# RMSNorm statistics of layers 1 to 3: squares in fp32, added over channel tiles on GpSimd, and two matmuls per 512 tokens in place of eight

## Chip, cores and metric

The kernel runs on the eight cores of one Trainium2 chip, one sequence of the batch to each core, with no traffic between them. The metric is the device time in microseconds (us) of the slowest core.

## What is computed

A decoder trunk of four layers over x of shape (8, 2048, 1024). Each layer starts with an RMSNorm over the 1024 channels, which is the part that the change touches:

```
def rmsnorm(x, g):
    y = xf * lax.rsqrt(jnp.mean(xf * xf, axis=-1, keepdims=True) + EPS)
    return (y * g.astype(jnp.float32)).astype(x.dtype)
...
for layer in range(DEPTH):
    h = rmsnorm(x, g_norm[layer])
    proj = h @ w_in[layer]          # u, v, gates, q, k, v of attention
    ...                             # spatial gating and dilated attention
    merged = g_a * (y_a @ w_proj_a[layer]) + g_b * (y_b @ w_proj_b[layer])
    x = x + merged @ w_out[layer]
return rmsnorm(x, g_final)
```

## The kernel before

x stays in SBUF as fp32, transposed: channels on the partitions in 8 tiles `ct` of 128, 2048 tokens along the row in 4 blocks `s` of 512. The mean over channels is a sum over partitions and over the 8 tiles: ScalarE writes the squares of each 128x512 tile as bf16 (`squares`, buffers `SQ`), and TensorE multiplies each by a 128x128 matrix of ones, 8 matmuls accumulated in one PSUM bank (`stats`). VectorE scales the sum (`variance`, L846), ScalarE takes Ln and Exp for the reciprocal root (`rstd`), and VectorE writes the normalised bf16 tile `HT` (`norm`, L863, 8 instructions a block).

Each engine has its own program, in an order written out by hand, and runs it strictly in that order with semaphore waits. At the end of a layer the order on TensorE is: the output projection of blocks 0 and 1 (`out_rows(0, j)`, j = 0 to 3, each of 4 groups of 8 matmuls), `out_rows(1, 0)` for blocks 2 and 3, statistics of blocks 0 and 1, `out_rows(1, 1)` to `out_rows(1, 3)`, two groups of the next layer's attention values (`v_rows(l+1, 0, 2)`, 16 matmuls of 256 columns each), statistics of blocks 2 and 3, and the other 30 groups of values. After a group of the output projection VectorE adds it from PSUM to x (L837), which frees its bank, and ScalarE squares the new tile. VectorE does `norm` of block 0 after `out_rows(1, 1)` and of block 1 after `out_rows(1, 2)`.

GpSimd issues nothing but the weight DMAs (L1168): 208 chunks of 128x8x256, 52 a layer, through four buffers. It waits for the TensorE group that frees the buffer of a chunk, then issues the next. The chunk that follows `out_rows(0, j)` or `out_rows(1, j)` is therefore issued when that call's last group is done.

Of the kernel before, what the change touches and what calls it, by code (L numbers as in the profile page):

```python
# [14 lines left out]
NL = 4  # L15
# [14 lines left out]
class Mem:  # L30


    def __init__(self, nc):
        self.arena = nc.alloc_sbuf_tensor("arena", [128, 212480 // 2], BF16)
        self.top = 0
        self.XT = self.new([8, S], F32)
        self.HT = self.new([8, S], BF16)
        vy = self.top
        self.VY = self.new([8, S], BF16)
        self.VN = self.VY.rearrange("p g (c f) -> p g c f", c=16)  # L40
        r = self.top
        self.top += 40 * 1024
        self.QT = [self.at(r + i * 4096, [S], BF16) for i in range(2)]
        self.KT = [self.at(r + 8192 + i * 4096, [S], BF16) for i in range(2)]
        self.VL0 = self.at(r + 16384, [16, 192], BF16)
        self.VL1 = self.at(r + 22528, [16, 192], BF16)
        self.VL2 = self.at(r + 28672, [8, 192], BF16)
        self.EXPD = [self.at(r + 31744 + i * 2304, [TABLE], F32) for i in range(2)]
        self.M = self.at(r, [8, S], BF16)


        self.W = [self.new([8, WCOLS], BF16) for _ in range(NSLOT)]
        self.GN = self.new([NL * 8], F32)
        self.GF = self.at(self.top - 256, [8], F32)
        self.TRI = self.new([128], F32)
        self.DIST = self.new([TABLE], F16)
        self.MULT = self.new([TABLE], BF16)
        self.ONES = self.new([128], BF16)
        t = self.top
        self.SQ = [[self.at(vy + (i * 8 + ct) * 1024, [512], BF16) for ct in range(8)] for i in range(2)]  # L60
        self.RSTD = [self.at(vy + 16384 + i * 2048, [512], F32) for i in range(4)]
        self.VST = [self.at(t + i * 1536, [4, 192], BF16) for i in range(6)]
        self.PT = [self.at(t + i * 2048, [2, 512], BF16) for i in range(NPT)]
        self.DD = [self.at(o, [512], F32) for o in (t + 12288, r + 38912)]
        self.MK = [self.at(t + 14336 + i * 2304, [2, TABLE], BF16) for i in range(2)]
        self.RAW = [self.at(o, [512], F32) for o in (r, r + 2048, r + 8192, r + 10240, r + 31744, r + 33792, r + 35840, t + 14336)]
        self.WSM = self.at(t + 10752, [8, 128], BF16)
        self.BSR = self.at(t + 12800, [8, 128], F32)
        self.T1 = [self.at(t + i * 1024, [512], BF16) for i in range(4)]
        self.GG = [self.at(t + i * 2048, [512], F32) for i in range(4)]  # L70
        self.SSQ = self.at(t + 8192, [2, 16], F32)
        self.JUNK = self.at(t + 8704, [512], BF16)
        self.UU = [self.at(t + i * 4096, [S], BF16) for i in range(2)]
        self.SGT = [self.at(t + 8704 + i * 1024, [512], BF16) for i in range(2)]
        self.GVB = self.at(r + 32768, [1024], F32)
        self.WST = self.at(r + 36864, [8, 128], F32)
# [120 lines left out]
    return chunks  # L197


class Values:  # L200


# [14 lines left out]
def tensor_program(eng, m, ps, sem, v, n_chunks):  # L217
    state = dict(chunk=0)

    def begin(key, *banks):  # L220

        for need in sorted({v.last[b] for b in banks if v.last[b]}):
            eng.wait_ge(sem["evac"][need[0]], need[1])
        v.uses[banks[0]] += 1
        v.bank[key] = banks[0]
        v.evac[key] = v.uses[banks[0]]
        for b in banks:
            v.last[b] = (banks[0], v.uses[banks[0]])

    def end(key, ins):  # L230
        ins.then_inc(sem["pe"], 1)
        v.groups += 1
        v.done[key] = v.groups

    def mm(out, lhsT, rhs, start, stop):
        return eng.matmul(out, lhsT=lhsT, rhs=rhs, start=start, stop=stop, skip_group_check=True)  # L236
# [16 lines left out]

    def stats(l, s, bank):
        begin(("stat", l, s), bank)
        for ct in range(8):
            eng.wait_ge(sem["sq"][s % 2], (l * 2 + s // 2) * 8 + ct + 1)
            i = mm(ps[bank][:, :], m.ONES, m.SQ[s % 2][ct], ct == 0, ct == 7)
        end(("stat", l, s), i)

# [36 lines left out]
    for l in range(NL):  # L297
# [188 lines left out]
        for hb in range(2):  # L486
            wv = [acquire(), acquire()]
            for i in range(16):
                bank = 4 + i % 4
# [104 lines left out]
def scalar_program(eng, m, ps, ps2, sem, v):  # L594
    def act(out, in_, func, scale=1.0):
        return eng.activation(out=out, in_=in_, func=func, scale=scale)  # L596

    def result(key):

        eng.wait_ge(sem["pe"], v.done[key])  # L600
        return v.bank[key]

    def squares(l, s, ct):
        if l > 0:
            k = ("wo", l - 1, s, ct)
            eng.wait_ge(sem["evac"][v.bank[k]], v.evac[k])
        elif ct in (0, 4):
            eng.wait_ge(sem["xs"][2 * s + ct // 4], 16)
        if s >= 2:
            eng.wait_ge(sem["pe"], v.done["stat", l, s - 2])  # L610
        elif l and ct == 0:
            eng.wait_ge(sem["pe"], v.done["stat", l - 1, s + 2])
        act(m.SQ[s % 2][ct], m.XT[:, ct, s * 512:(s + 1) * 512], AF.Square).then_inc(sem["sq"][s % 2], 1)
# [44 lines left out]
    for l in range(NL):  # L658
# [44 lines left out]
        for hp in range(8):  # L703
            t, n = hp * TASKS, 4 * hp
# [24 lines left out]
        for n in range(8):  # L729
            for s in range(4):  # L730
# [38 lines left out]
        for n in range(32):  # L769
            hb, i = n // 16, n % 16  # L770
# [5 lines left out]
            bank = result(key)  # L776
# [385 lines left out]

def gpsimd_program(eng, m, sem, v, d, chunks):

    for i, w in enumerate(chunks):
        if i >= NSLOT:
            eng.wait_ge(sem["pe"], v.freed[i - NSLOT])
        eng.dma_start(out=m.W[i % NSLOT], in_=w.rearrange("(kt p) f -> p kt f", p=128)).then_inc(sem["w"][i % NSLOT], 16)  # L1168
        if i == NSLOT - 1:
            eng.dma_start(out=m.DIST, in_=d["dist"]).then_inc(sem["tables"], 16)  # L1170
            eng.dma_start(out=m.MULT, in_=d["mult"]).then_inc(sem["tables"], 16)
# [83 lines left out]
def build():  # L1255
    nc = bass.Bass("TRN2", target_bir_lowering=False)
    d = {}

    def dram(name, shape, dt, kind):
        d[name] = nc.dram_tensor(name, shape, dt, kind=kind).ap()  # L1260

    dram("x", [D, S], F32, "ExternalInput")
    dram("out", [D, S], F32, "ExternalOutput")
    dram("w_in", [NL, D, 9216], F32, "ExternalInput")
    for name in ("w_pa", "w_pb", "w_o"):
        dram(name, [NL, D, D], F32, "ExternalInput")
    dram("w_s", [NL, 128, 1024], F32, "ExternalInput")
    dram("bs", [NL, 128, 1024], F32, "ExternalInput")
    dram("gvb", [NL, 128, 1024], F32, "ExternalInput")
    dram("gn", [128, NL * 8], F32, "ExternalInput")  # L1270
    dram("gf", [128, 8], F32, "ExternalInput")
    dram("tri", [128, 128], F32, "ExternalInput")
    dram("dist", [128, TABLE], F32, "ExternalInput")
    dram("mult", [128, TABLE], F32, "ExternalInput")
    dram("vd", [S, 8, 192], BF16, "Internal")

    m = Mem(nc)
    psum = nc.alloc_psum_tensor("ps", [128, 4096], F32)
    ps = [psum[:, i * 512:(i + 1) * 512] for i in range(8)]
    ps2 = [psum[:, i * 1024:(i + 1) * 1024] for i in range(4)]  # L1280
    v = Values()
    counts(v)
    chunks = weight_chunks(d)
    with contextlib.ExitStack() as st:  # L1284
        one = lambda name: st.enter_context(nc.semaphore(name))
        sem = {name: one(name) for name in (
            "pe", "const", "gn", "ones", "lnv", "rstd", "ht", "wst", "wsm", "mixed", "gvb", "silu", "bsr", "vones", "vl2", "mkx", "mk", "tables",
            "masked", "lnd", "dd", "yb", "ssq0", "ssq", "vsum", "vvar", "vln", "vrstd", "vn", "tanh", "ug", "m")}
        for name, n in (("evac", 8), ("w", NSLOT), ("sq", 2), ("xs", 8), ("vst", 6), ("vl0", 4), ("vl1", 4), ("os", 8)):
            sem[name] = [one("%s%d" % (name, i)) for i in range(n)]  # L1290
        block = st.enter_context(nc.Block())
        block.tensor(lambda eng: tensor_program(eng, m, ps, sem, v, len(chunks)))
        block.scalar(lambda eng: scalar_program(eng, m, ps, ps2, sem, v))
        block.vector(lambda eng: vector_program(eng, m, ps, sem, v))
        block.gpsimd(lambda eng: gpsimd_program(eng, m, sem, v, d, chunks))
        block.sync(lambda eng: sync_program(eng, m, sem, v, d))
    return nc
# [44 lines left out]
```

## Time and profile before

| | |
|---|---|
| median of 3 runs | 3195.51 us (3194.38 to 3199.26) |
| the profiled execution's own time | 3196.52 us |
| its span, first to last instruction of the slowest core | 3195.0 us |
| the eight cores' spans | 3184.7 to 3195.0 us |
| granted TensorE clock, mean of each core | 0.997 to 0.999 of full speed |
| busy: TensorE, VectorE, ScalarE, GpSimd | 97%, 54%, 46%, 6% |

The profile is of one execution, on its slowest core, core 0. Times within it count from the first instruction. PE is TensorE, DVE is VectorE, ACT is ScalarE, POOL is GpSimd. All matmuls have the line L236 and most VectorE and ScalarE instructions the line of a helper (L837, L596), so the stages are told apart by time. SBUF is one tensor `arena`, PSUM one tensor `ps`.

### The profile page before, as it was taken

What the parts mean: (1) busy time and instruction counts of PE and PEld (TensorE: products, weight loads), DVE (VectorE), ACT (ScalarE), POOL (GpSimd) and SP (SyncE); (2) the same over time, 40 slices, a digit from 0 to 9 for tenths busy, and PEclk for the clock granted to TensorE, in tenths of its full rate; (3) what the DMA queues carried; (4) which work ended last, traced back from release to release, by engine and by line L of the source; (5) the groups of instructions that cost most, each with busy time, mean ns of one, the idle gap of its engine ahead of it and who ended that gap; (6) DMA issues with size and microseconds to landing.
All of it is one profiled execution on the core that took longest, in us unless ns stands there. A gap on an engine that the chain in (4) does not pass through costs nothing.

```text
span 3195.0 us, 65885 instructions; the slowest of 8 cores (3184.7 to 3195.0 us)
## 1 busy us (share of the span) xinstructions
PE 3112.8 (97%) x24267; PEld 1788.1 (56%) x24608; DVE 1718.3 (54%) x2781; ACT 1470.4 (46%) x2317; POOL 183.7 (6%) x214
## 2 busy tenths in 40 slices
PE   6999999999999999999999999999999999999998
PEld 4666447444766645744476664664447665465443
DVE  4588324643568822564357872257344886236635
ACT  3488416322268832631227872353132886244213
POOL 0000000000000000000000000000010000000000
PEclk9999999999999999999999999999999999999999
DMA  7645233324554533322455542233345444233236
GB/s 186 122 90 99 47 40 41 40 32 55 105 113 86 97 53 40 41 31 36 60 118 102 102 92 29 39 41 41 40 60 137 90 102 79 34 41 41 27 40 145
DMA packets 414532, 224.85 MB, mean 70 GB/s; under 512 B 174736, under 2 KB 404496, under 8 KB 414224
## 3 DMA queue, kind: packets, MB, share of 16 engines
q0 software_dynamic: 216608, 109.36, 27.0%
q1 hardware_dynamic: 197616, 111.26, 12.5%
q8 instruction: 208, 3.41, 0.4%
q14 instruction: 100, 0.82, 0.1%
HBM read 296.37 MB, written 33.55 MB: 103 GB/s over the span
## 4 chain that ended last, share of the span: by engine, by line
PE 94%; DVE 2%; issue 2%; DMA 2%; ACT 1%; DVEq 0%; POOL 0%; ACTq 0%; SPq 0%; POOLq 0%
PE ps L236 94%; DVE arena L863 1%; DMA arena<-w_in 1%; ACT arena L596 1%; DVE arena L837 0%; DMA arena<-x 0%; POOL arena L1168 0%; DVEq L1284 0%; DVE arena L846 0%; DVEq L857 0%; DVEq L854 0%; ACTq L600 0%; ACTq L793 0%; SPq L1187 0%; DVEq L841 0%
## 5 line engine op out<-in xcount | busy, mean ns | idle before, releaser
L236 PE MATMUL ps<-arena 128*128 128x512 bf16 (+5 forms) x24267 | 3112.8, 292 | 69.9 <-ACT arena L596 37.6
L236 PEld LDWEIGHTS ps<-arena 128*128 128x128 bf16 (+1 forms) x24608 | 1788.1, 101 | 1394.3 <-issue 122.9
L596 ACT ACTIVATE arena<-ps 128x512 bf16<-128x512 f32 (+4 forms) x1600 | 1096.3, 706 | 1436.8 <-PE ps L236 1386.9
L837 DVE TENSOR_TENSOR arena<-ps,arena 128x512 bf16<-128x512 f32 (+2 forms) x768 | 518.6, 688 | 758.7 <-PE ps L236 712.1
L837 DVE TENSOR_TENSOR arena<-arena 128x1024 bf16<-128x1024 bf16 (+4 forms) x1000 | 581.9, 592 | 322.1 <-ACT arena L596 297.9
L596 ACT ACTIVATE arena<-arena 128x512 bf16<-128x512 f32 (+2 forms) x432 | 258.6, 626 | 172.7 <-DVE arena L837 127.5
L1168 POOL DMA_DIRECT2D arena<-w_in x144 | 126.4, 880 | 1920.4 <-PE ps L236 1919.5
L837 DVE TENSOR_TENSOR ps<-ps,arena 128x512 f32<-128x512 f32 x128 | 79.8, 692 | 130.5 <-PE ps L236 130.5
L863 DVE SCALAR_TENSOR_TENSOR arena<-arena 128x512 bf16<-128x512 f32 (+1 forms) x160 | 108.0, 746 | 5.3 <-ACT arena L596 5.3
L913 DVE CAST arena<-ps 128x512 bf16<-128x512 f32 x128 | 88.3, 690 | 39.6 <-PE ps L236 37.7
L881 DVE CAST arena<-ps 128x512 bf16<-128x512 f32 x64 | 43.9, 687 | 113.4 <-PE ps L236 110.3
L916 DVE CAST arena<-ps 128x512 bf16<-128x512 f32 x128 | 88.3, 690 | 23.9 <-PE ps L236 20.3
L1075 DVE SCALAR_TENSOR_TENSOR arena<-arena 128x512 bf16<-128x512 bf16 x128 | 88.6, 692 | 13.4
L1070 DVE SCALAR_TENSOR_TENSOR arena<-arena,ps 128x512 bf16<-128x512 bf16 x128 | 87.1, 680 | 0.0
L779 ACT ACTIVATE arena<-arena 128x512 bf16<-128x512 f32 x128 | 80.7, 631 | 12.1 <-ACT arena L596 0.4
L596 ACT ACT_TABLE_LOAD x29 | 37.2, 1283 | 94.2 <-DVE arena L837 33.2
L1168 POOL DMA_DIRECT2D arena<-w_o x32 | 28.0, 878 | 300.3 <-PE ps L236 300.3
L846 DVE TENSOR_SCALAR arena<-ps 128x512 f32<-128x512 f32 x20 | 13.8, 691 | 49.6 <-PE ps L236 49.6
L1168 POOL DMA_DIRECT2D arena<-w_pa x16 | 14.0, 877 | 382.5 <-PE ps L236 382.5
L1168 POOL DMA_DIRECT2D arena<-w_pb x16 | 14.0, 876 | 360.5 <-PE ps L236 360.5
L1061 DVE TENSOR_SCALAR arena<-arena 128x1024 bf16<-128x1024 bf16 x64 | 25.7, 481 | 8.3 <-ACT arena L596 8.3
L965 DVE COPY arena<-ps 128x512 f32<-128x512 f32 x32 | 22.1, 691 | 6.9 <-PE ps L236 6.3
(11 smaller groups left out, 34.0 us busy)
## 6 DMA issues: line engine op xcount, KB each, us to landing
arena<-w_in POOLq DMA_DIRECT2D x144, 512.0 KB, 7.2
arena<-vd SPq DMA_DIRECT2D x256, 192.0 KB, 3.9
vd<-arena SPq DMA_DIRECT2D x128, 192.0 KB, 2.0
arena<-w_o POOLq DMA_DIRECT2D x32, 512.0 KB, 6.8
arena<-vd SPq DMA_DIRECT2D x32, 384.0 KB, 6.4
arena<-x SPq DMA_DIRECT2D x8, 1024.0 KB, 12.3
arena<-w_pb POOLq DMA_DIRECT2D x16, 512.0 KB, 5.8
arena<-w_pa POOLq DMA_DIRECT2D x16, 512.0 KB, 5.8
```

The source lines that it names most:

```text
L236: return eng.matmul(out, lhsT=lhsT, rhs=rhs, start=start, stop=stop, skip_group_check=True)
L596: return eng.activation(out=out, in_=in_, func=func, scale=scale)
L779: eng.activation(out=m.JUNK, in_=gg, func=AF.Square, scale=1.0, accum_out=m.SSQ[:, hb, i:i + 1]).then_inc(sem["ssq"], 1)
L837: return eng.tensor_tensor(out=out, in0=a, in1=b, op=op)
L863: eng.scalar_tensor_tensor(out=out, in0=x, scalar=g, in1=m.RSTD[s], op0=ALU.mult, op1=ALU.mult).then_inc(sem["ht"], 1)
L881: eng.tensor_copy(out=m.VST[n % 6].rearrange("p a (h c) -> p a h c", h=3)[:, :, 0:3:2, :], in_=ps[bank][:, :].rearrange("p (a h c) -> p a ...
L913: eng.tensor_copy(out=m.QT[hp % 2][:, s * 512:(s + 1) * 512].rearrange("p (r m) -> p r m", r=16), in_=ps[bank].rearrange("p (m r) -> p r m ...
L916: eng.tensor_copy(out=m.KT[hp % 2][:, s * 512:(s + 1) * 512], in_=ps[bank]).then_inc(sem["evac"][bank], 1)
L1061: eng.tensor_scalar(out=m.VN[:, :, c, :], in0=m.VN[:, :, c, :], scalar1=m.SSQ[:, 0, c:c + 1], scalar2=None, op0=ALU.mult).then_inc(sem["vn ...
L1070: eng.scalar_tensor_tensor(out=sg, in0=sg, scalar=1.0, in1=ps[bank][:, :], op0=ALU.add, op1=ALU.mult).then_inc(sem["evac"][bank], 1)
L1075: eng.scalar_tensor_tensor(out=uu, in0=uu, scalar=0.5, in1=sg, op0=ALU.mult, op1=ALU.mult).then_inc(sem["ug"], 1)
L1168: eng.dma_start(out=m.W[i % NSLOT], in_=w.rearrange("(kt p) f -> p kt f", p=128)).then_inc(sem["w"][i % NSLOT], 16)
```

## The change

Layers 1 to 3 only; the first layer's statistics and the final norm stay as they are.

- ScalarE writes the squares as fp32 into a ring of six buffers `SQF`. From the seventh on, a square also waits until GpSimd has read the one six before it. The wait for the statistics matmuls of two blocks before is gone.
- GpSimd adds the 8 squares of a block in fp32 into `SUM[s]` (the first is a copy). It does so in pieces of 4 instructions (2 tiles of 2 blocks) behind each weight DMA of the eight that follow an `out_rows` call (`add_squares`).
- After the fourth piece GpSimd splits each of the two sums into two bf16 parts, a rounded copy `hi` and the rest `lo`.
- TensorE's `stats` multiplies `hi` and `lo` by the ones: 2 matmuls where there were 8. They wait for the semaphore `hl`.

```
@@ squares (ScalarE)
+            if l < NL:
+                k = square_index(l, s, ct)
+                if k >= 6:
+                    eng.wait_ge(sem["sum"], k - 5)
+                act(m.SQF[k % 6], m.XT[:, ct, s * 512:(s + 1) * 512], AF.Square).then_inc(sem["sqf"], 1)
+                return
@@ stats (TensorE)
+        if 0 < l < NL:
+            eng.wait_ge(sem["hl"], 2 * ((l - 1) * 4 + s + 1))
+            mm(ps[bank][:, :], m.ONES, m.HL[s % 2][0], True, False)
+            end(("stat", l, s), mm(ps[bank][:, :], m.ONES, m.HL[s % 2][1], False, True))
+            return
@@ gpsimd_program
+    def add_squares(l, sp, j):
+        for ct in (2 * j, 2 * j + 1):
+            for s in (2 * sp, 2 * sp + 1):
+                k = square_index(l, s, ct)
+                eng.wait_ge(sem["sqf"], k + 1)
+                if ct == 0:
+                    eng.tensor_copy(out=m.SUM[s], in_=m.SQF[k % 6]).then_inc(sem["sum"], 1)
+                else:
+                    eng.wait_ge(sem["sum"], k - 1)
+                    eng.tensor_tensor(out=m.SUM[s], in0=m.SUM[s], in1=m.SQF[k % 6], op=ALU.add).then_inc(sem["sum"], 1)
+        if j < 3:
+            return
+        for s in (2 * sp, 2 * sp + 1):
+            hi, lo = m.HL[s % 2]
...
+            eng.wait_ge(sem["sum"], square_index(l, s, 7) + 1)
+            eng.tensor_copy(out=hi, in_=m.SUM[s]).then_inc(sem["hl"], 1)
+            eng.wait_ge(sem["hl"], 2 * n + 1)
+            eng.tensor_tensor(out=lo, in0=m.SUM[s], in1=hi, op=ALU.subtract).then_inc(sem["hl"], 1)
     for i, w in enumerate(chunks):
         if i >= NSLOT:
             eng.wait_ge(sem["pe"], v.freed[i - NSLOT])
         eng.dma_start(out=m.W[i % NSLOT], ...)
+        l, j = divmod(i - 48, 52)
+        if i >= 48 and l < NL - 1 and j < 8:
+            add_squares(l + 1, j // 4, j % 4)
```

On GpSimd, at the first of the three layer ends, before the change there are only DMA issues:

```order
L1168 DMA arena<-w_in 128x8x256
L1168 DMA arena<-w_o 128x8x256 x8
L1168 DMA arena<-w_in 128x8x256 x16
L1168 DMA arena<-w_pb 128x8x256
```

In the changed program the same place reads as follows, from the DMA ahead of the fourth piece of blocks 0 and 1 on. L1194 is the add, L1203 the rounded copy, L1205 the rest, L1191 the copy that starts a sum.

```order
L1210 DMA arena<-w_o 128x8x256
L1194 TENSOR_TENSOR arena<-arena 128x512 x4
L1203 CAST arena<-arena 128x512
L1205 TENSOR_TENSOR arena<-arena 128x512
L1203 CAST arena<-arena 128x512
L1205 TENSOR_TENSOR arena<-arena 128x512
L1210 DMA arena<-w_in 128x8x256
L1191 COPY arena<-arena 128x512 x2
L1194 TENSOR_TENSOR arena<-arena 128x512 x2
L1210 DMA arena<-w_in 128x8x256
L1194 TENSOR_TENSOR arena<-arena 128x512 x4
L1210 DMA arena<-w_in 128x8x256
```

The eight instructions below the first DMA belong to blocks 0 and 1, up to the second `lo`; the weight DMAs of the next layer now stand behind them and behind one another's adds. The fourth piece of blocks 2 and 3, not shown, is again four adds and the two splits.

On TensorE, at the same layer end, the last group of the output projection, the two groups of values and the statistics of blocks 2 and 3 read before the change:

```order
L236 MATMUL ps<-arena 128x512 [waits evac1]
L236 MATMUL ps<-arena 128x512 x7
L236 MATMUL ps<-arena 128x256 [waits w0,w1,ht,evac4]
L236 MATMUL ps<-arena 128x256 x15
L236 MATMUL ps<-arena 128x256 [waits evac5]
L236 MATMUL ps<-arena 128x256 x15
L236 MATMUL ps<-arena 128x512 [waits evac2,sq0]
L236 MATMUL ps<-arena 128x512 [waits sq0] x7
L236 MATMUL ps<-arena 128x512 [waits evac3,sq1]
L236 MATMUL ps<-arena 128x512 [waits sq1] x7
L236 MATMUL ps<-arena 128x256 [waits evac6]
```

and after it, from the first group of values:

```order
L244 MATMUL ps<-arena 128x256 [waits w0,w1,ht,evac4]
L244 MATMUL ps<-arena 128x256 x15
L244 MATMUL ps<-arena 128x256 [waits evac5]
L244 MATMUL ps<-arena 128x256 x15
L244 MATMUL ps<-arena 128x512 [waits evac2,hl]
L244 MATMUL ps<-arena 128x512
L244 MATMUL ps<-arena 128x512 [waits evac3,hl]
L244 MATMUL ps<-arena 128x512
L244 MATMUL ps<-arena 128x256 [waits evac6]
```

The place of the statistics is the same, with 2 matmuls where there were 8; the wait for each ScalarE square (`sq0`, `sq1`) has become one wait for both GpSimd parts (`hl`).

## Rows read from the trace of the kernel before

**Rows 1.** The page: busy time, share of the span, instructions.

```profile
PE 3112.8 (97%) x24267; PEld 1788.1 (56%) x24608; DVE 1718.3 (54%) x2781; ACT 1470.4 (46%) x2317; POOL 183.7 (6%) x214
```

**Rows 2.** The page: the chain that ended last, by engine.

```profile
PE 94%; DVE 2%; issue 2%; DMA 2%; ACT 1%; DVEq 0%; POOL 0%; ACTq 0%; SPq 0%; POOLq 0%
```

**Rows 3.** TensorE's waits over the span: total us, times, longest us.

```profile
PE ps L236 <- ACT arena L596: 37.6, 34, 15.8
...
PE ps L236 <- DVE arena L837: 2.5, 3, 1.1
```

**Rows 4.** Timeline, first layer end, blocks 0 and 1: start us, us, engine.

```profile
797.57 0.88 POOL L1168 DMA_DIRECT2D arena<-w_o  x1 [6.03 <-PE ps L236]
...
804.47 0.88 POOL L1168 DMA_DIRECT2D arena<-w_in  x1 [6.03 <-PE ps L236]
805.76 0.69 DVE L846 TENSOR_SCALAR arena<-ps 128x512 f32<-128x512 f32 x1 [1.04 <-PE ps L236]
...
807.49 0.69 DVE L846 TENSOR_SCALAR arena<-ps 128x512 f32<-128x512 f32 x1 [1.04 <-PE ps L236]
807.83 6.31 ACT L596 ACTIVATE arena<-arena 128x512 f32<-128x512 f32 x11
```

**Rows 5.** Timeline, the same layer end, blocks 2 and 3.

```profile
814.83 0.88 POOL L1168 DMA_DIRECT2D arena<-w_in  x1 [9.48 <-PE ps L236]
815.00 5.38 DVE L863 SCALAR_TENSOR_TENSOR arena<-arena 128x512 bf16<-128x512 f32 x8
...
820.30 2.48 DVE L837 TENSOR_TENSOR arena<-ps,arena 128x512 f32<-128x512 f32 x4
...
821.74 0.88 POOL L1168 DMA_DIRECT2D arena<-w_in  x1 [6.03 <-PE ps L236]
822.69 5.38 DVE L863 SCALAR_TENSOR_TENSOR arena<-arena 128x512 bf16<-128x512 f32 x8
827.99 2.48 DVE L837 TENSOR_TENSOR arena<-ps,arena 128x512 f32<-128x512 f32 x4
...
828.82 31.34 PE L236 MATMUL ps<-arena 128*128 128x256 bf16 x269 [0.72 <-DVE arena L837]
828.83 2.42 ACT L596 ACTIVATE arena<-arena 128x512 bf16<-128x512 f32 x4 [5.27 <-DVE arena L837]
829.03 0.88 POOL L1168 DMA_DIRECT2D arena<-w_in  x1 [6.42 <-PE ps L236]
...
834.31 0.69 DVE L846 TENSOR_SCALAR arena<-ps 128x512 f32<-128x512 f32 x1 [1.65 <-PE ps L236]
...
836.04 0.69 DVE L846 TENSOR_SCALAR arena<-ps 128x512 f32<-128x512 f32 x1 [1.03 <-PE ps L236]
```

**Rows 6.** Timeline, the same instant at the second and third layer end.

```profile
1612.66 12.56 PE L236 MATMUL ps<-arena 128*128 128x256 bf16 x97 [1.07 <-DVE arena L837]
...
2394.82 10.38 PE L236 MATMUL ps<-arena 128*128 128x256 bf16 x77 [0.72 <-DVE arena L837]
```

**Rows 7.** VectorE by shape: count, busy us, mean ns, idle before.

```profile
L863 DVE SCALAR_TENSOR_TENSOR arena<-arena 128x512 bf16<-128x512 f32 x128 | 86.3, 746 | 3.2 <-ACT arena L596 3.2
L837 DVE TENSOR_TENSOR arena<-ps,arena 128x512 f32<-128x512 f32 x128 | 86.2, 689 | 95.5 <-PE ps L236 95.5
...
L837 DVE TENSOR_TENSOR arena<-arena 128x1024 bf16<-128x1024 f32 x4 | 4.9, 1215 | 0.0
```

**Rows 8.** ScalarE by shape.

```profile
L596 ACT ACTIVATE arena<-arena 128x512 bf16<-128x512 f32 x192 | 111.7, 623 | 143.6 <-DVE arena L837 127.5 <-DMA arena<-x 16.0
L596 ACT ACTIVATE arena<-arena 128x512 f32<-128x512 f32 x168 | 105.5, 630 | 28.6 <-DVE arena L846 14.4 <-ACT arena L596 0.8
```

**Rows 9.** Timeline, TensorE after its wait for a weight DMA.

```profile
102.81 9.49 PE L236 MATMUL ps<-arena 128*128 128x512 bf16 x32 [4.31 <-DMA arena<-w_in]
```

**Rows 10.** Windows there: us, busy PE, PEld, DVE, ACT, POOL, granted clock, DMA share, GB/s.

```profile
102.00:103.00 1.00, 0.20 (x1) 0.29 (x3) 0.00 (x0) 0.00 (x0) 0.00 (x0) 0.50 0.59 39
...
107.00:108.00 1.00, 1.00 (x4) 0.40 (x3) 0.00 (x0) 0.00 (x0) 0.00 (x0) 0.65 1.08 131
```

More of the change, by code:

```diff
@@ L60, in __init__ @@
         self.SQ = [[self.at(vy + (i * 8 + ct) * 1024, [512], BF16) for ct in range(8)] for i in range(2)]
+        self.SQF = [self.at(vy + i * 2048, [512], F32) for i in range(6)]
+        self.HL = [[self.at(vy + 12288 + (2 * i + j) * 1024, [512], BF16) for j in range(2)] for i in range(2)]
+        self.SUM = [self.at(vy + 24576 + i * 2048, [512], F32) for i in range(4)]
         self.RSTD = [self.at(vy + 16384 + i * 2048, [512], F32) for i in range(4)]
@@ L197, in weight_chunks, with square_index @@
     return chunks
+def square_index(l, s, ct):
+    return (l - 1) * 32 + s // 2 * 16 + ct * 2 + s % 2
 class Values:
@@ L255, in stats @@
         begin(("stat", l, s), bank)
+        if 0 < l < NL:
[3 more added lines that the diff above has]
+            return
         for ct in range(8):
-            eng.wait_ge(sem["sq"][s % 2], (l * 2 + s // 2) * 8 + ct + 1)
+            eng.wait_ge(sem["sq"][s % 2], (l // NL * 2 + s // 2) * 8 + ct + 1)
             i = mm(ps[bank][:, :], m.ONES, m.SQ[s % 2][ct], ct == 0, ct == 7)
@@ L1163, in gpsimd_program @@
 def gpsimd_program(eng, m, sem, v, d, chunks):
+    def add_squares(l, sp, j):
[12 more added lines that the diff above has]
+            hi, lo = m.HL[s % 2]
+            n = (l - 1) * 4 + s
+            if s > 1:
+                eng.wait_ge(sem["pe"], v.done["stat", l, s - 2])
+            eng.wait_ge(sem["sum"], square_index(l, s, 7) + 1)
+            eng.tensor_copy(out=hi, in_=m.SUM[s]).then_inc(sem["hl"], 1)
+            eng.wait_ge(sem["hl"], 2 * n + 1)
+            eng.tensor_tensor(out=lo, in0=m.SUM[s], in1=hi, op=ALU.subtract).then_inc(sem["hl"], 1)
     for i, w in enumerate(chunks):
@@ L1287, in build @@
             "pe", "const", "gn", "ones", "lnv", "rstd", "ht", "wst", "wsm", "mixed", "gvb", "silu", "bsr", "vones", "vl2", "mkx", "mk", "tables",
-            "masked", "lnd", "dd", "yb", "ssq0", "ssq", "vsum", "vvar", "vln", "vrstd", "vn", "tanh", "ug", "m")}
+            "masked", "lnd", "dd", "sqf", "sum", "hl", "yb", "ssq0", "ssq", "vsum", "vvar", "vln", "vrstd", "vn", "tanh", "ug", "m")}
         for name, n in (("evac", 8), ("w", NSLOT), ("sq", 2), ("xs", 8), ("vst", 6), ("vl0", 4), ("vl1", 4), ("os", 8)):
```

## The prediction

> **What bounds the kernel now.** I read the page's busy times first: TensorE is busy in 97% of the span, VectorE in 54%, ScalarE in 46%, GpSimd in 6%, GpSimd's share being DMA issues but for four tiny memsets [rows 1]. The chain that ended last says the same from the other side: 94% of it is TensorE [rows 2]. Of TensorE's waits the longest in sum is on ScalarE, 37.6 us in 34 pieces, while VectorE's operations hold it up for only 2.5 us in three pieces [rows 3]. So a matmul taken out saves its time, and a wait put ahead of one costs its time, unless something nearby is late anyway. The timeline of the first layer end shows what is nearby. The three pieces of VectorE's 2.5 us are there, one at each of the three layer ends that change: TensorE starts on the new layer's values 0.72, 1.07 and 0.72 us late behind VectorE [rows 5, 6]. From 815.0 to 830.5 VectorE has no gap: norm of block 0, four additions to x, norm of block 1, four additions [rows 5]. So in this stretch VectorE is as critical as TensorE.
>
> **What is removed.** The two variances of blocks 0 and 1 start 1.73 us apart, with eight matmuls between them [rows 4], 0.216 us each. The change takes out 6 in each of 12 statistics groups: 72 x 0.216 = 15.5 us, 5.2 us at each layer end. Nothing that waits for these sums can be done earlier unless the sums themselves are ready, so the rest is about when `hi` and `lo` are ready. The squares cost ScalarE the same in either type, 623 ns to bf16 and 630 ns to fp32 [rows 8].
>
> **The price of GpSimd's work.** It computes nothing in this trace, so its adds have to be bounded. The lower end is VectorE's own 128x512 operation on fp32, 0.69 us. The upper end is twice VectorE's operation on two SBUF inputs, 2 x 0.746 = 1.5 us. Between them lies VectorE's operation on 1024 fp32 pairs, 1.215 us [rows 7]. I take 1.2 us an add: no row decides between the ends, and this one is nearest to their middle. For the copy to bf16 I take ScalarE's 0.63 us [rows 8], with 0.5 and 0.8 as ends. A hand-over by semaphore takes about 0.1 us: the variance ends at 806.45, and from 828.68, when the first addition of the last four is over, TensorE needs 0.14 us to start [rows 4, 5].
>
> For the add, the Trainium skill (GPSIMD Engine Reference, section 3.1) has 4497 ns for 2048 fp32 elements against VectorE's 2293 ns, and calls GpSimd the wrong choice for ordinary elementwise work; a quarter is 1.12 us, an estimate from that page. By it the sum below would be about 3 us smaller; no trace so far shows an add on GpSimd.
>
> **Blocks 0 and 1.** GpSimd's DMA issue behind the last group of `out_rows(0, 3)` ends at 797.57 + 0.88 = 798.45 [rows 4]. The three earlier pieces are through by then: an interval between two issues is 6.91 us (804.47 - 797.57), less 0.88 leaves 6.03 for four adds of 1.2. The fourth piece then takes 4 x 1.2 = 4.8, to 803.25; the two splits are (0.1 + 0.63 + 0.1 + 1.2) + (0.63 + 0.1 + 1.2) = 4.0, to 807.25. With 0.14 to TensorE and two matmuls (0.43) the second sum is ready at 807.8. Before, its variance started at 807.49, so it was ready at 807.4. So TensorE, free at 804.4, waits about as long as the 12 matmuls took, the 2.6 us are gone, and 0.4 us is lost. Queued behind the splits on GpSimd is the DMA issue that stood at 804.47, now 2.8 us later; it is wanted only by the values at 828.8, so it costs nothing, and would only if it slipped by more than 10 us. The issues behind it are hidden likewise.
>
> **Blocks 2 and 3.** Here the order is tight. The last four squares start at 828.83 and end by 831.25, since VectorE frees them late; the fourth DMA issue ends at 829.91 [rows 5]. In between TensorE has only two groups of values, 3.5 us, before the statistics; the matmuls of these used to follow the squares one by one. Now four adds and two splits stand between: 829.91 + 4.8 + 4.0 + 0.57 = 839.3, and 0.4 more from above, 839.7. Before, the variance of block 3 started at 836.04, so its sum was ready at 835.94. That is 3.75 us lost, with the 2.6 us of removed matmuls already counted.
>
> **VectorE beside the adds.** The second and third piece of blocks 2 and 3 run behind the DMA issues at 814.83 and 821.74, so at the same time as the two norms (815.00 and 822.69, 5.38 us each) [rows 5]. Both engines then read pairs of fp32 tiles from SBUF. Nothing in this trace shows such a pair side by side; the DMA issue at 814.83 takes 0.88 us as anywhere, and the norm beside it 5.38 us as the one without, so issuing does not disturb, but it does not read tiles. The bounds are nothing, and full exclusion: each of the four adds holds back a norm by 1.2, so 4.8 a norm, 9.6 for both. I take half, 4.8. VectorE has no gap in this stretch, so the last squares come 4.8 later: first square at 829.46 + 4.8 + 0.4 = 834.66, adds from 834.75 to 839.55, splits to 843.55, second sum at 844.1, which is 8.2 us after 835.94. The opposite way to share comes out the same: if VectorE always went first, the second piece would end at 820.8 + 4.8 = 825.6, the third, held until norm 1 ends at 828.5, at 833.3, the fourth after its DMA issue at 839.0, the sum at 839.0 + 4.57 = 843.6, 7.6 us late.
>
> **The clock.** TensorE now waits over 4 us at once before the statistics of block 2. The only comparable place before is the 4.31 us wait that ends at 102.81 [rows 9]. After it the granted clock is 0.50 (the 1.2 GHz level) from 102 on and reaches full speed again between 107 and 108 [rows 10]: 4.9 us at half speed, so 2.4 us lost. I count it once at each layer end. The wait of blocks 0 and 1 is in two pieces of about 1.5 us; after waits of 0.72 and 1.07 us nothing slows, so no loss there.
>
> **The sum.** One layer end: 0.4 (inside the 8.2) + 8.2 - 0.4 + 2.4 = 10.6 us. The three ends are alike [rows 5, 6], so 3 x 10.6 = 31.8 us on the profiled execution's 3196.5, that is 3228.3; the median of the runs is 1.0 lower, so **3227 us**. Between the layer ends TensorE's program is unchanged and nothing there was waiting for a due time, so nothing is won back.
>
> **The rivals.**
> - *Adds and norms do not disturb each other.* Then a layer end costs 3.75 + 2.4 = 6.15 us, 18.5 in all: 3214 us. For it speaks the undisturbed norm beside a DMA issue; against it that only the issue is seen there. Chance 0.20.
> - *They exclude each other in turn, and VectorE pays in full.* The norms take 9.6 us more, the sum of block 3 comes 13.0 us late, with the clock 15.4 a layer end, 46 in all: 3241 us. For it: VectorE has no gap to absorb a delay. Against it: the pieces need not lie fully under the norms. Chance 0.23.
> - *GpSimd can't keep the pace.* Above (6.91 - 0.88) / 4 = 1.51 us an add, the pieces pile up, and the six-deep ring holds up the squares as well. At 1.7 us blocks 0 and 1 are 3 x 0.8 + 6 x 0.5 = 5.4 us worse, blocks 2 and 3 as much again: 10.6 + 10.8, 64 us in all, 3259 us. Chance 0.07.
> - *The other side: the adds are as quick as VectorE's, and the kernel gets faster.* At 0.69 us an add and 0.5 a copy GpSimd has both splits of blocks 0 and 1 by 803.9, so TensorE waits under half a microsecond and wins 2.2; blocks 2 and 3 end at 829.91 + 2.8 + 2.7 + 0.57 = 836.0, no loss; no wait is long enough for the clock. That gives 3 x 2.2 = 6.6 us: 3189 us. It decides at an add of about 0.89 us, where 0.4 + 3.35 - 12 x (1.2 - 0.89) is zero, and it needs undisturbed norms as well. Chance 0.04; that the terms just cancel and no change can be seen, 0.04.
>
> On the second rival the Trainium skill (SBUF — State Buffer, section "SBUF: two separate sides") states a rule: VectorE with two SBUF inputs and GpSimd reading SBUF share a port pair as an exclusive lock, and whichever starts first has it for its whole instruction. By that rule 3241 us is the case, or near it; no run here shows it yet.
>
> **How the numbers follow.** The likeliest is the halfway case with a chance of 0.42. A measurement of this kernel can tell about 0.2%, 6.4 us, from no change. The range runs from below the case without disturbance to above the full one, with 1.0 to 1.3 us an add: 3207 to 3246 us; it leaves out the slow GpSimd, the faster case and no change. Slower 0.92, within 0.2% 0.04, faster 0.04.
>
> **What would show it.** In the profile after: adds near 1.2 us from start to start on GpSimd, and the copies near 0.6; TensorE waiting on GpSimd, about 1 and 1.5 us at blocks 0 and 1, and 4 us or more at block 2, in each of three layer ends; norms longer than 5.38 us, or adds longer beside a norm than at blocks 0 and 1; TensorE's wait for VectorE before the first values grown from 0.72 us to about 5; a granted clock of 0.50 after the wait. The prediction fails if adds take under 0.9 or over 1.5 us, if the norms keep 5.38 us and the adds their pace too, or if the clock holds through a wait of 4 us.

## The result, and the profile after

The change makes the kernel slower: the ratio of its time to the kernel before is 1.0161, 95% interval [1.0132, 1.019]. The median of four runs is 3251.64 us against 3195.56. Medians here and below hold some runs disturbed by a lower clock on one die, which the ratios leave out; without the one of these four the times are 3238.1, 3243.7 and 3259.6 us. The last is the profiled one, and the ratio counts it. In it cores 4 and 5 ran the start of layer 1 (the first layer is layer 0), from about 850 to 972 us, at a granted clock of 0.81, where core 0 has 1.00 from 855 on; that costs them (1 - 0.81) x 122, some 23 us, an estimate. The other two times are 42.6 and 48.1 us above the median before. I read core 0, whose clock does not show this.

The cores of the changed kernel:

```profile
core 0: 3228.5 us, clock 0.992
...
core 5: 3258.1 us, clock 0.984
```

The page after is of core 5. TensorE has 72 matmuls fewer to make: the weight loads show it, 24608 before [rows 1] and 24536 now, while some matmul records are missing from the trace of before. Yet its idle time has grown, from 69.9 to 89.4 us. Its busy time has grown too, since a matmul lasts longer at a lower clock. Norm (L882 now, L863 before) has gone from 108.0 to 134.2 us for the same 160 instructions, and GpSimd has its adds. Line, engine, operation, count, busy us and mean ns, idle before. Two lines of the page before:

```profile
L236 PE MATMUL ps<-arena 128*128 128x512 bf16 (+5 forms) x24267 | 3112.8, 292 | 69.9 <-ACT arena L596 37.6
...
L863 DVE SCALAR_TENSOR_TENSOR arena<-arena 128x512 bf16<-128x512 f32 (+1 forms) x160 | 108.0, 746 | 5.3 <-ACT arena L596 5.3
```

and of the page after:

```profile
L244 PE MATMUL ps<-arena 128*128 128x512 bf16 (+5 forms) x24536 | 3156.4, 295 | 89.4 <-ACT arena L609 37.4
L244 PEld LDWEIGHTS ps<-arena 128*128 128x128 bf16 (+1 forms) x24536 | 1794.4, 102 | 1451.1 <-issue 207.7
...
L882 DVE SCALAR_TENSOR_TENSOR arena<-arena 128x512 bf16<-128x512 f32 (+1 forms) x160 | 134.2, 908 | 5.3 <-ACT arena L609 5.3
...
L1194 POOL TENSOR_TENSOR arena<-arena 128x512 f32<-128x512 f32 x84 | 107.9, 1312 | 25.1 <-ACT arena L609 24.9
```

TensorE's waits on core 0 (total us, times, longest). The wait for ScalarE is that of [rows 3], 37.6 before; the wait for VectorE was 2.5 us, and that for GpSimd is new:

```profile
PE ps L244 <- ACT arena L609: 36.7, 35, 15.6
PE ps L244 <- DVE arena L856: 28.4, 6, 7.5
PE ps L244 <- POOL arena L1205: 18.2, 12, 2.4
```

The first layer end on core 0, blocks 0 and 1, answers to [rows 4]; start us, us, engine. L1203 and L1205 are the rounded copy and the rest. GpSimd first, then TensorE:

```profile
789.18 0.91 POOL L1210 DMA_DIRECT2D arena<-w_o  x1 [1.02 <-ACT arena L609]
790.12 4.94 POOL L1194 TENSOR_TENSOR arena<-arena 128x512 f32<-128x512 f32 x4
795.01 0.60 POOL L1203 CAST arena<-arena 128x512 bf16<-128x512 f32 x1
795.75 1.15 POOL L1205 TENSOR_TENSOR arena<-arena 128x512 bf16<-128x512 f32 x1
...
797.60 1.16 POOL L1205 TENSOR_TENSOR arena<-arena 128x512 bf16<-128x512 f32 x1
```

```profile
797.05 0.59 PE L244 MATMUL ps<-arena 128*128 128x512 bf16 x2 [1.51 <-POOL arena L1205]
798.90 17.86 PE L244 MATMUL ps<-arena 128*128 128x512 bf16 x80 [1.26 <-POOL arena L1205]
```

The second variance starts at 799.61 (its line is not shown), 10.4 us after the DMA issue at 789.18; before it was 807.49 - 797.57 = 9.9 us. So 0.5 us is lost here, where 0.4 was forecast: an add takes 4.94 / 4 = 1.23 us.

Blocks 2 and 3, VectorE, GpSimd and TensorE of core 0, answer to [rows 5]:

```profile
807.12 10.88 DVE L882 SCALAR_TENSOR_TENSOR arena<-arena 128x512 bf16<-128x512 f32 x8
...
820.33 8.74 DVE L882 SCALAR_TENSOR_TENSOR arena<-arena 128x512 bf16<-128x512 f32 x8
...
838.71 0.69 DVE L865 TENSOR_SCALAR arena<-ps 128x512 f32<-128x512 f32 x1 [4.53 <-PE ps L244]
840.56 0.69 DVE L865 TENSOR_SCALAR arena<-ps 128x512 f32<-128x512 f32 x1 [1.16 <-PE ps L244]
```

```profile
807.88 4.92 POOL L1194 TENSOR_TENSOR arena<-arena 128x512 f32<-128x512 f32 x4
...
819.60 6.28 POOL L1194 TENSOR_TENSOR arena<-arena 128x512 f32<-128x512 f32 x4 [4.83 <-ACT arena L609]
...
830.66 4.93 POOL L1194 TENSOR_TENSOR arena<-arena 128x512 f32<-128x512 f32 x4 [3.93 <-ACT arena L609]
```

```profile
818.75 3.61 PE L244 MATMUL ps<-arena 128*128 128x512 bf16 x16 [1.99 <-DVE arena L856]
829.82 5.74 PE L244 MATMUL ps<-arena 128*128 128x256 bf16 x32 [7.45 <-DVE arena L856]
837.97 0.63 PE L244 MATMUL ps<-arena 128*128 128x512 bf16 x1 [2.41 <-POOL arena L1205]
```

The first norm takes 10.88 us and the second 8.74; both took 5.38 before. TensorE's wait before the first values has grown from 0.72 to 7.45 us, and one of 1.99 us has come in the output projection, which needs banks that VectorE has not emptied. From the DMA issue behind `out_rows(0, 3)` to the last variance it is 840.56 - 789.18 = 51.4 us; before it was 836.04 - 797.57 = 38.5. So 12.9 us are lost by then, against the 8.2 forecast.

Narrower windows on core 0 show how the engines meet. First norm, then second:

```profile
806.95 0.91 POOL L1210 DMA_DIRECT2D arena<-w_in  x1 [0.26 <-issue]
807.12 6.25 DVE L882 SCALAR_TENSOR_TENSOR arena<-arena 128x512 bf16<-128x512 f32 x1
...
820.33 1.09 DVE L882 SCALAR_TENSOR_TENSOR arena<-arena 128x512 bf16<-128x512 f32 x1
...
821.34 1.75 DVE L882 SCALAR_TENSOR_TENSOR arena<-arena 128x512 bf16<-128x512 f32 x1
```

In the first, one instruction that takes 0.75 us alone lasts 6.25 us, until the four adds (807.88 to 812.80) are over. In the second the engines take turns: VectorE's instructions last up to 1.75 us, and the four adds take 6.28 instead of 4.92.

The granted clock of TensorE after its waits, core 0, is 0.50 (the 1.2 GHz level) twice. Each line has the window, its length, busy us of TensorE, weight loads, VectorE, ScalarE and GpSimd, then the clock, DMA share and GB/s:

```profile
828.00:832.00 4.00, 2.18 (x11) 1.56 (x12) 4.00 (x8) 2.18 (x4) 1.34 (x2) 0.50 0.92 124
834.00:836.00 2.00, 1.56 (x14) 1.13 (x11) 0.18 (x1) 0.29 (x1) 2.00 (x3) 0.97 0.27 98
838.00:840.00 2.00, 1.16 (x3) 0.28 (x3) 0.69 (x1) 0.50 (x1) 1.15 (x1) 0.50 0.00 0
```

It stays 0.50 up to 844. The first time is hidden, since TensorE waits again afterwards. The second is paid: from the last variance to the start of the norm of block 3 it is 14.9 us (840.56 to 855.44), before 12.9 (836.04 to 848.94), so 2.0 us. The norm of block 3 before, and after (the window ends within it):

```profile
848.94 5.38 DVE L863 SCALAR_TENSOR_TENSOR arena<-arena 128x512 bf16<-128x512 f32 x8
```

```profile
855.44 4.72 DVE L882 SCALAR_TENSOR_TENSOR arena<-arena 128x512 bf16<-128x512 f32 x7
```

This layer end costs 12.9 + 2.0 = 14.9 us. The other two, read between the same places, cost 12.5 + 0.0 and 12.9 + 2.4: at the second the clock is back at 1.00 before the last variance. In sum it is 42.8 us on core 0. Its span grew by only 33.5 us, since the DMA issue behind `out_rows(0, 3)` comes 8.4 us earlier than before. Most of this lead arose near 100 us: TensorE's wait for a weight DMA there was 0.5 us in place of 4.3, and the clock did not fall behind it (mean 1.00 from 94 to 112 us, before 0.81).

### The profile page after: what moved, and what is told of

It is laid out like the page before. It is cut to its first block, busy times and chain, and to the rows that moved or that the text cites. A ratio compares the mean times of both kernels' runs of the same rounds, so it can differ in the third digit from the quotient of the medians.

```text
span 3258.1 us, 66364 instructions; the slowest of 8 cores (3224.5 to 3258.1 us)
## 1 busy us (share of the span) xinstructions
PE 3156.4 (97%) x24536; PEld 1794.4 (55%) x24536; DVE 1746.0 (54%) x2781; ACT 1470.7 (45%) x2317; POOL 318.9 (10%) x334
## 4 chain that ended last, share of the span: by engine, by line
PE 93%; issue 2%; DVE 2%; DMA 1%; ACT 1%; POOL 1%; DVEq 0%; ACTq 0%; POOLq 0%; SPq 0%
PE ps L244 93%; DVE arena L882 2%; DMA arena<-w_in 1%; ACT arena L609 1%; DMA arena<-x 1%; POOL arena L1205 0%; DVE arena L856 0%; POOL arena L1203 0%; POOL arena L1194 0%; POOL arena L1210 0%; DVEq L1329 0%; DVE arena L865 0%; DVEq L873 0%; ACTq L613 0%; ACTq L812 0%
## 5 line engine op out<-in xcount | busy, mean ns | idle before, releaser
L244 PE MATMUL ps<-arena 128*128 128x512 bf16 (+5 forms) x24536 | 3156.4, 295 | 89.4 <-ACT arena L609 37.4
L609 ACT ACTIVATE arena<-arena 128x512 f32<-128x512 f32 (+2 forms) x432 | 258.8, 626 | 204.1 <-DVE arena L856 151.7
L882 DVE SCALAR_TENSOR_TENSOR arena<-arena 128x512 bf16<-128x512 f32 (+1 forms) x160 | 134.2, 908 | 5.3 <-ACT arena L609 5.3
L1194 POOL TENSOR_TENSOR arena<-arena 128x512 f32<-128x512 f32 x84 | 107.9, 1312 | 25.1 <-ACT arena L609 24.9
```

The lines of the kernel that those rows point to most:

```text
L882: eng.scalar_tensor_tensor(out=out, in0=x, scalar=g, in1=m.RSTD[s], op0=ALU.mult, op1=ALU.mult).then_inc(sem["ht"], 1)
L1194: eng.tensor_tensor(out=m.SUM[s], in0=m.SUM[s], in1=m.SQF[k % 6], op=ALU.add).then_inc(sem["sum"], 1)
```

## Experiments

My theory after the result: VectorE's norms and GpSimd's adds exclude each other, and that is most of the loss. The main rival: the sums are late by GpSimd's own chain of adds and splits, wherever it runs. Ratios are to the kernel before, with 95% intervals. The code cuts show only the lines that matter; `...` stands for lines left out.

| kernel | ratio | median us |
|---|---|---|
| as changed | 1.0161 [1.0132, 1.019] | 3251.6 |
| blocks 0 and 1 alone | 1.0013 [1.0002, 1.0025] | 3203.8 |
| blocks 2 and 3 alone | 1.0124 [1.0104, 1.0144] | 3235.6 |
| root in PSUM | 1.0075 [1.0058, 1.0093] | 3220.5 |
| serial adds | 1.0161 [1.0143, 1.0179] | 3247.5 |
| TensorE kept busy | 1.0118 [1.0091, 1.0145] | 3234.9 |
| copies beside the norms | 1.0101 [1.0065, 1.0137] | 3276.3 |
| blocks 0 and 1 on VectorE | 0.9979 [0.9966, 0.9992] | 3190.8 |
| blocks 0 and 1, six tiles on GpSimd | 0.9974 [0.9944, 1.0004] | 3194.6 |
| combined | 0.9952 [0.9938, 0.9966] | 3183.1 |

### Blocks 0 and 1 alone

```
-        if 0 < l < NL:
+        if 0 < l < NL and s < 2:            # stats and squares
-        if i >= 48 and l < NL - 1 and j < 8:
+        if i >= 48 and l < NL - 1 and j < 8 and sp == 0:
```

> Only blocks 0 and 1 of layers 1 to 3 go through GpSimd; blocks 2 and 3 have their eight bf16 squares and eight matmuls again. No add then runs beside a norm. Theory 1 (exclusion: norms of VectorE and adds of GpSimd keep each other out, and most of the loss comes from there): both norms back to 5.4 us, the waits of 1.5 and 1.3 us before the two statistics stay and eat the 2.6 us of removed matmuls; 3194 to 3201 us, the upper end if the clock drops after the two waits. Rival 2 (the sums come late wherever GpSimd makes them, by its chain of adds and splits): the same 0 to 2 us a layer end here, so no more than 3201 us; the two part in the next kernels. Rival 3 (the loss is TensorE's clock, from any wait): a drop to 0.50 at each of the three ends on every core, 6 us or more.

No gain, and a small loss of 0.13%, about 4 us. Both norms are 5.38 us again. The waits of 1.5 and 1.3 us are there, and the clock falls behind them at most layer ends: in windows of 15 us around the two waits it is 0.77 to 0.91 at 18 of the 24 layer ends of the eight cores, and 1.00 at the other six. Core 0, second layer end:

```profile
1587.38 0.59 PE L255 MATMUL ps<-arena 128*128 128x512 bf16 x2 [1.89 <-POOL arena L1214]
1589.23 10.94 PE L255 MATMUL ps<-arena 128*128 128x512 bf16 x37 [1.26 <-POOL arena L1214]
```

```profile
1590.00:1592.00 2.00, 2.00 (x6) 0.73 (x5) 0.69 (x1) 1.90 (x4) 0.00 (x0) 0.50 0.09 11
```

At the first end of the same core it stays 1.00 after waits of 1.52 and 1.26 us. The 0.5 us a layer end and this clock, which I had left out here, are all that I find to explain the small loss.

### Blocks 2 and 3 alone

The same edit with `s > 1` and `sp == 1`; in addition the first square of block 2 waits for the statistics of block 1.

> Only blocks 2 and 3 go through GpSimd. Theory 1 (exclusion): first norm 10.9 us, second 8.7 us, TensorE waits 2.0 us and 7.5 us for VectorE, then 3 us for the splits, and a slow clock after each; 14 to 15 us a layer end, 3236 to 3242 us, that is all of the loss. Rival 2 (late sums alone): 3.4 us a layer end plus 2.4 for the clock, 3207 to 3213 us.

The loss is 1.24% here, about 40 us, so most of it, with the norms of the changed kernel:

```profile
811.37 10.89 DVE L895 SCALAR_TENSOR_TENSOR arena<-arena 128x512 bf16<-128x512 f32 x8
...
824.58 8.76 DVE L895 SCALAR_TENSOR_TENSOR arena<-arena 128x512 bf16<-128x512 f32 x8
```

### The reciprocal root in PSUM

```
+        rs = ps[bank][:, :] if 0 < l < NL and s < 2 else m.RSTD[s]    # variance, rstd and norm alike
...
+            if l and n == 2:                                          # values on TensorE, first use of that bank
+                eng.wait_ge(sem["ht"], (l * 4 + 2) * 8)
```

> The changed kernel, but the reciprocal root of blocks 0 and 1 of layers 1 to 3 is kept in its PSUM bank, so a norm instruction reads one tile from SBUF and one from PSUM. All adds, splits and waits stay. Theory 1 (exclusion, tied to two SBUF operands on VectorE): each norm back to about 5.5 us, TensorE's 7.5 us wait back to under 1 us, what is left is the late last piece and its clock: 4 to 6 us a layer end, 3207 to 3214 us. Rival 2 (late sums): the norms are not the cause, 3235 to 3245 us as changed. Rival 4 (any two engines reading SBUF slow each other): norms stay above 8 us.

This tells the theories apart. All adds and splits run as before and at their full pace; VectorE's second operand has moved. The variance and ScalarE's Ln and Exp now work on that PSUM bank too, and TensorE's third group of values waits for the norm of block 1, since it reuses the bank. The norms, the adds beside the first of them, and TensorE's waits on core 0:

```profile
815.34 5.35 DVE L888 SCALAR_TENSOR_TENSOR arena<-arena,ps 128x512 bf16<-128x512 f32 x8
...
823.00 5.35 DVE L888 SCALAR_TENSOR_TENSOR arena<-arena,ps 128x512 bf16<-128x512 f32 x8
```

```profile
816.10 4.95 POOL L1200 TENSOR_TENSOR arena<-arena 128x512 f32<-128x512 f32 x4
```

```profile
829.09 3.65 PE L244 MATMUL ps<-arena 128*128 128x256 bf16 x32 [0.66 <-DVE arena L860]
837.23 1.01 PE L244 MATMUL ps<-arena 128*128 128x512 bf16 x2 [4.48 <-POOL arena L1211]
```

About half of the loss is gone: the ratio falls from 1.0161 to 1.0075, and the four times behind it (3216.4 to 3224.6 us) have a mean some 21 us under that of 3238.1 and 3243.7. What stays is the late last piece, the 4.48 us wait. From DMA issue (797.41) to last variance (840.20) it is 42.8 us, 4.3 more than before; 3.75 was the forecast for norms undisturbed. The time is some 6 us over the end of my expectation; core 0 (3214 us) is where it should be, the slowest core is at 3223, and why is open. The rule in the Trainium skill (SBUF — State Buffer, section "SBUF: two separate sides") is that VectorE with two SBUF inputs and GpSimd reading SBUF lock each other out. By that rule a norm with one SBUF operand is free of it, and the trace agrees, 5.35 against 10.88 us. Where it says that the one who starts first has the port for its whole instruction, the first norm of the changed kernel waited longer, for four instructions, 6.25 us.

So both theories hold a part: the slower norms make about half of the loss, and what stays with norms at full pace, the late last piece and the clock behind it, makes the other half.

### Serial adds

```
-                    eng.wait_ge(sem["sum"], k - 1)
+                    eng.wait_ge(sem["sum"], k)
```

> The changed kernel, with each add waiting for the end of the add just before it instead of the one two before. In the changed kernel one instruction of the first norm stood still for 6.25 us while four adds ran, and in the second norm the two engines took turns. Theory 5 (the first norm is shut out for the whole piece because the adds overlap each other, so that the port is never free between them): with every add completed before the next, the first norm takes turns too and falls from 10.9 to about 9 us, 1.5 us a layer end, less 0.1 us for each add's wait in the last piece: 3 to 4 us in all. Rival 6 (the first norm loses because the adds were queued behind a DMA issue, whatever stands between them): the first norm stays at 10.9 us and the time does not fall.

```profile
815.61 2.60 DVE L882 SCALAR_TENSOR_TENSOR arena<-arena 128x512 bf16<-128x512 f32 x1
...
821.48 1.75 DVE L882 SCALAR_TENSOR_TENSOR arena<-arena 128x512 bf16<-128x512 f32 x1
```

```profile
815.61 10.27 DVE L882 SCALAR_TENSOR_TENSOR arena<-arena 128x512 bf16<-128x512 f32 x8
...
828.20 8.75 DVE L882 SCALAR_TENSOR_TENSOR arena<-arena 128x512 bf16<-128x512 f32 x8
```

The first part of the expectation held: the longest instruction of the first norm falls from 6.25 to 2.60 us, and the engines take turns. The DMA issue still stands right ahead of the adds (815.44), so it alone does not shut VectorE out for a whole piece; adds that do not wait for each other were needed for that. They are not enough: the second norm of the changed kernel took turns without that wait, and why stays open; its adds stood still for squares first, instead of following a DMA issue directly. The size did not hold: the norm falls only to 10.27 us, as each turn costs nearly an add anyway, and every add now takes 5.5 / 4 = 1.38 us. In sum no gain.

### TensorE kept busy

Matmuls into the free bank 7, whose result nobody reads: 5 before the statistics of block 0, 4 before block 1, 30 before the first values, 16 before block 2, 4 before block 3.

```
+    def warm(n):
...
+        for _ in range(n):
+            mm(ps[7][:, :], m.ONES, m.M[:, 0, 0:512], True, True)
```

> The changed kernel with dummy matmuls, into a free PSUM bank, in the places where TensorE waits: 5 and 4 before the statistics of blocks 0 and 1, 30 before the first group of values, 16 and 4 before the statistics of blocks 2 and 3. They end before the wait does, so they move nothing by themselves. If the slow clock after the waits is a part of the loss: granted clock 1.00 through the layer ends, 2.4 us less at each for the matmuls after the last statistic, and about 2 us on those cores whose clock falls at blocks 0 and 1; 7 to 13 us in all, 3227 to 3235 us. Rival (the clock only slows matmuls that would wait anyway): no change, 3236 to 3247 us.

1.0118 against 1.0161, but the two intervals overlap, and the second ratio counts the run with cores 4 and 5 at 0.81. Against the other two runs of the changed kernel (3238.1 and 3243.7 us) the four here (3232.6 to 3236.8) are about 6 us less, which is close to the 2.0 + 0.0 + 2.4 us that core 0 lost behind its last statistics. What is left, 1.18% or 37.7 us, is about what the three late last variances come to, 12.9 + 12.5 + 12.9 = 38.3. The clock stays up almost everywhere, and every core has a mean of 0.997 or 0.998. Core 0, first layer end:

```profile
838.00:840.00 2.00, 1.42 (x7) 0.45 (x5) 0.00 (x0) 0.00 (x0) 1.85 (x4) 1.00 0.28 101
840.00:842.00 2.00, 1.50 (x7) 0.59 (x8) 0.69 (x1) 0.41 (x1) 1.66 (x2) 1.00 0.00 0
```

### Copies beside the norms

Eight adds are replaced by copies, so this kernel leaves four tiles of blocks 2 and 3 out of the sum; it serves only to time a GpSimd instruction that reads one tile.

```
-                if ct == 0:
+                if ct == 0 or (sp == 1 and 2 <= ct < 6):
...
```

> The changed kernel, with the eight adds that run beside the norms (tiles 2 to 5 of blocks 2 and 3) replaced by copies of the same tile over the sum, so this part of the sum is left out. A copy reads one tile from SBUF where an add reads two, and takes 0.57 us from start to start instead of 1.23. If GpSimd shuts VectorE out whenever it reads SBUF at all: the first norm is longer by 0.6 + 4 x 0.57 = 2.9 us, to 8.3, the second to about 7; 4 to 5 us less than the changed kernel at each layer end, 3225 to 3232 us. Rival (only two-input operations on both sides collide): both norms 5.4 us as in the run with the root in PSUM, 3214 to 3222 us.

```profile
818.68 7.17 DVE L882 SCALAR_TENSOR_TENSOR arena<-arena 128x512 bf16<-128x512 f32 x8
...
828.17 6.34 DVE L882 SCALAR_TENSOR_TENSOR arena<-arena 128x512 bf16<-128x512 f32 x8
```

A GpSimd instruction that reads one tile holds VectorE up too, by less than I expected (1.8 and 1.0 us instead of 2.9 and 1.6). The ratio, 1.0101, is 3228 us on the median of before, where it was expected; the two times behind it are 3225.0 and 3233.6 us.

### Blocks 0 and 1 on VectorE

The order on VectorE, shortened (several calls on one line):

```
+            for g in range(16):
+                out_group(g % 2, g // 2)
+                if g:
+                    add_square(g - 1)     # tensor_tensor into SUM on VectorE
+            add_square(15)
+            out_group(2, 0); split_hi(0); out_group(3, 0); split_lo(0)
+            out_group(2, 1); split_hi(1); split_lo(1); out_group(3, 1)
```

> Blocks 0 and 1 only, and the adds and the two splits on VectorE instead of GpSimd, each add behind the next addition to x; blocks 2 and 3 as before the change. In that stretch VectorE works 0.69 us of every 1.73 us, so an add of 0.67 to 0.75 us fits behind each. Theory 1 with the late sums of GpSimd as the only reason why blocks 0 and 1 won nothing: the splits are ready when TensorE gets there, no wait before either statistic, 12 matmuls saved at each of three ends, 7.8 us less than before: 3187 to 3190 us against 3195.5. Rival: the fourth group's addition to x slips by 0.4 us or more, and TensorE or the norm is late by as much; 3190 to 3196 us.

Faster than before, by 0.21% [0.08%, 0.34%]. No wait stands before the statistics; VectorE's adds (L1161) fill its gaps, and its cast to bf16 takes 0.42 us:

```profile
797.03 0.68 DVE L1161 TENSOR_TENSOR arena<-arena 128x512 f32<-128x512 f32 x1
...
799.27 0.42 DVE L1165 CAST arena<-arena 128x512 bf16<-128x512 f32 x1
```

### Blocks 0 and 1, six tiles on GpSimd

```
-        if j < 3:
+        if j < 2:          # split behind the third piece
             return
...
+            mm(ps[bank][:, :], m.ONES, m.SQD[s][0], False, False)     # tiles 6 and 7 directly
```

> Blocks 0 and 1 only, on GpSimd, but it sums just the first six tiles and splits behind the third piece, one out_rows call (6.9 us) earlier; the last two squares go to TensorE directly as bf16, so a statistic has 4 matmuls instead of 8. If the wait of 1.5 and 1.3 us came from the late splits alone, it is gone, no clock drop follows, and 8 matmuls are saved at each end: 3 x 1.73 = 5.2 us less than before, 3189 to 3193 us. Rival (GpSimd work in this stretch costs something else, such as weight DMAs issued late): 3195 us or more, with a wait for a weight chunk.

The interval holds 1, so the time alone doesn't decide. The trace does on the mechanism: TensorE's list of waits has no GpSimd in it, and the splits are over at 800.1, before the statistics at about 803.8. GpSimd is quick enough where the work is early enough. The times behind the ratio lie at 3188.7 to 3196.1 us, around the 3189 to 3193 expected.

### Combined

This kernel joins VectorE's adds for blocks 0 and 1, six tiles on GpSimd for blocks 2 and 3, and the root in PSUM.

> All the cures together. Blocks 0 and 1: adds and splits on VectorE, as in the kernel that does that alone. Blocks 2 and 3: GpSimd sums the first six tiles and splits behind the third piece, the last two squares go to TensorE directly; the reciprocal root of blocks 0 and 1 lies in PSUM, so that the norms read one tile from SBUF while the adds run. If exclusion and the late last piece were the only losses of blocks 2 and 3: norms 5.4 us, both splits ready by about 832 us at the first layer end where the statistics start at about 831, so at most 1 us of waiting, and 8 of 16 matmuls saved: 1.7 us, less that wait, on top of the 2.6 us of blocks 0 and 1; 3 to 4.3 us at each end, 9 to 13 us less than before, 3183 to 3187 us. Rival (moving GpSimd's work to the tightest stretch costs more than it saves, by the splits being late or by the next weight chunks): no better than the kernel with VectorE alone, 3188 to 3193 us.

```profile
805.31 5.34 DVE L924 SCALAR_TENSOR_TENSOR arena<-arena,ps 128x512 bf16<-128x512 f32 x8
...
812.97 5.35 DVE L924 SCALAR_TENSOR_TENSOR arena<-arena,ps 128x512 bf16<-128x512 f32 x8
```

```profile
819.06 46.21 PE L261 MATMUL ps<-arena 128*128 128x256 bf16 x414 [0.66 <-DVE arena L896]
```

0.9952 [0.9938, 0.9966]: 0.48% less than before, by the ratio 15 us, and the lowest ratio of all. The adds still run beside the norms (807.14 and 812.98), and neither slows. The statistics of blocks 2 and 3 follow without a wait. By the interval it saves 11 to 20 us, which reaches into the 9 to 13 expected.

## Why the prediction was wrong

It said 3227 us, 3207 to 3246, and slower. The direction held, and so did blocks 2 and 3 as the main place of the loss; the size did not. It forecast 31.8 us; by the ratio 51 came, and on core 0 the three layer ends cost 42.8. Where the time came to lie against the 3246 us turns on the profiled run: the other two, 3238.1 and 3243.7 us, lie inside the range, near its upper end and around the 3241 us of the rival with full exclusion. The three late last variances took 38.3 us for the 24.6 forecast, and the clock behind them 4.4 for 7.2; that makes the 11.0 us between 31.8 and 42.8. Of the remaining 8.6 some 6 are the profiled run with its cores 4 and 5: the mean of the three times is 3247.1 us, of the other two 3240.9.

- **Bound and removal.** Right: six matmuls fewer in each of 12 groups, and the changed kernel nowhere kept that gain.
- **Price of GpSimd's work.** Right: 1.23 us an add for 1.2, 0.60 us a cast for 0.63. The estimate of 1.12 from the Trainium skill (GPSIMD Engine Reference, section 3.1) was low; the measurement decides.
- **Blocks 0 and 1.** Right on the wait, 0.5 us lost for 0.4. Wrong on the clock: "after waits of 0.72 and 1.07 us nothing slows, so no loss there". The waits were 1.5 and 1.3 us with two matmuls between, and behind such a pair the clock fell to 0.50 on some cores, not on others; where blocks 0 and 1 went alone, it fell at 18 of 24 layer ends, and the kernel lost 0.13%.
- **VectorE beside the adds.** This is the step that failed: "I take half, 4.8". The norms grew by 5.5 and 3.4 us, 8.9 in sum, and the last variance came 12.9, 12.5 and 12.9 us late at the three ends instead of 8.2. With the operand in PSUM, so without exclusion, it came 4.3 us late. The rival with full exclusion had 13.0 us at this place and 3241 us in all, and I gave it 0.23. Half was a choice between two bounds that no row supported; nothing in the trace spoke for sharing. Its upper bound of 4.8 a norm was too low for the first norm as well (5.5): the instruction that started at 807.12, 0.76 us before the first recorded start of an add, lasted to 0.57 us after the last add.
- **If VectorE always went first.** That did not occur; GpSimd's adds went first at the first norm, and they took turns at the second.
- **Blocks 2 and 3, late last piece.** Right: 4.3 us with norms undisturbed, for 3.75.
- **The clock there.** The size was near, 2.0, 0.0 and 2.4 us for 2.4 each on core 0, but the reason was not. The forecast had a wait of over 4 us for GpSimd before the statistics of block 2; this wait was 2.41 us at the first end, 2.01 and 1.78 at the others. The long one, 7.45 us, stood before the first values, on VectorE, for which about 5 was forecast; the clock fell behind it, at no cost. A further wait of 1.99 us, in the output projection, was not forecast. With norms undisturbed the wait before block 2 was 4.48 us, as the forecast had it.
- **The slowest core.** The forecast reckoned with one core. Core 0 grew by 33.5 us in the profiled execution, 42.8 at the layer ends less 8.4 won ahead of them and 0.9 elsewhere; the metric is the slowest of eight. What brought cores 4 and 5 to 0.81 at the start of layer 1 stays open; no run here tells.

## What to carry to other kernels

Before giving GpSimd work on tiles in SBUF, look what VectorE does at that time: here an instruction with two operands in SBUF waited for whole adds, and moving one operand to PSUM removed that. A sum taken off TensorE only paid here where it was ready when TensorE came to it; leaving the last tiles to TensorE let the slower engine end early. Where a cost has two far bounds and no row between, forecast both as cases and don't take the middle.

## What the hardware showed that I had not expected

- Four adds of GpSimd in a row kept one VectorE instruction waiting 6.25 us; with each add completed before the next, the longest wait was 2.60 us.
- A copy on GpSimd, which reads one tile, also lengthens the norm beside it, from 5.38 to 7.17 and 6.34 us.
- Two waits of 1.5 to 1.9 and 1.26 us, with two matmuls between them, can bring the granted clock to 0.50 for some 5 us, and at another layer end of the same core they don't.
- With matmuls whose result nobody reads in its waits, TensorE kept a granted clock of 1.00 at the first layer end of core 0, where it otherwise fell to 0.50.
